# First group of a hybrid mixer: another order of weights, projections and casts

## What was changed

The plan of group 0 is reordered: v, u, ck, ga, then the small weight product (`wprep`), queries, mixing, the scores of the prompts, the transposes for group 1, and gb last. The projections v, u and ck of group 0 go over the first half of the weight for all four tiles and then over the second. gb is loaded behind all activations of group 1, into the staging of ck; the tables csk and csq and the small weights w_uqn, w_ukT and w_uqr are loaded later. VectorE casts both halves of ga. The scores of the prompts are issued for two heads at a time, the 64-row matmuls of the two heads next to each other.

```diff
-        out = [("v", 0, t) for t in range(4)] + [("u", 0, h) for h in range(4)] + [("wprep",)]
-        out += [("ck", 0, t) for t in range(4)] + [("ckr", 0), ("vr", 0), ("xsq", 1, 0), ("xsq", 1, 1)]
-        out += [("ga", 0, 0), ("ga", 0, 1), ("ga", 0, 2), ("ctq", 0), ("ga", 0, 3), ("ctk", 0), ("xsq", 1, 2),
-                ("xsq", 1, 3), ("xrs", 1), ("qr", 0, 0), ("gb", 0, 0), ("q", 0, 0), ("gb", 0, 1), ("q", 0, 1),
-                ("gb", 0, 2), ("qr", 0, 1), ("gb", 0, 3), ("mix", 0, 0), ("q", 0, 2), ("trk", 1, 0), ("mix", 0, 1),
-                ("trk", 1, 1), ("q", 0, 3), ("mix", 0, 2), ("trk", 1, 2), ("mix", 0, 3), ("trk", 1, 3)]
+        out = [("v", 0, t) for t in range(4)] + [("u", 0, h) for h in range(4)] + [("ck", 0, t) for t in range(4)]
+        out += [("ckr", 0), ("vr", 0), ("ga", 0, 0), ("ga", 0, 1), ("ga", 0, 2), ("ga", 0, 3), ("wprep",), ("ctq", 0)]
+        out += [("xsq", 1, 0), ("xsq", 1, 1), ("ctk", 0), ("q", 0, 0), ("q", 0, 1), ("qr", 0, 0), ("q", 0, 2)]
+        out += [("xsq", 1, 2), ("xsq", 1, 3), ("xrs", 1), ("q", 0, 3), ("qr", 0, 1)] + [("mix", 0, t) for t in range(4)]
+        out += [("ps", p, c, hh) for p in range(2) for c in range(2) for hh in range(2)]
+        out += [("trk", 1, q) for q in range(4)] + [("gb", 0, h) for h in range(4)]
...
-    if g == 1:
-        out += [("ps", p, c, hh) for p in range(2) for c in range(2) for hh in range(2)]
...
-                  "ga": (ada_st[6], ada_st[7]), "gb": (ada_st[0], ada_st[1])}
+                  "ga": (ada_st[6], ada_st[7]), "gb": (ada_st[4], ada_st[5])}
...
+            def first_group(key, n):
+
+                bank = [open_f((key, 0, i)) for i in range(4)]
+                for half in range(2):
+                    pe.wait_ge(*cast_done(key, half))
+                    for i in range(4):
+                        for kc in range(4 * half, 4 * half + 4):
+                            w = w_in[key][:, kc * n:(kc + 1) * n]
+                            h = hT[0][:, kc * 512:(kc + 1) * 512]
...
+                        if half == 1:
+                            ins.then_inc(F_full, 1)
...
+                    for hh in range(2):
+                        for s in range(2):
+                            k0, q0 = tok0(0, 2 * s + c), 3 * 2048 + (2 * p + hh) * 512 + s * 256
+                            pe.matmul(bank[hh][:, s * 256:(s + 1) * 256], lhsT=ckvT[:, k0:k0 + 128],
+                                      rhs=QpT[:, q0:q0 + 256], start=(s == 0), stop=False,
+                                      skip_group_check=True)
                     for s in range(2):
...
+                        for hh in range(2):
+                            ins = pe.matmul(bank[hh][:, s * 256:(s + 1) * 256],
+                                            lhsT=KrT[hh * 64:hh * 64 + 64, k0:k0 + 128],
+                                            rhs=QrU[hh * 64:hh * 64 + 64, r0:r0 + 256], start=False, stop=(s == 1),
+                                            skip_group_check=True)
...
+                    if PS_N[step] == 7:
+                        cast("gb")
...
+                    if g == 0 and t == 0:
+                        cast("ck")
                     if g == 0 and t == 3:
-                        cast("ck")
+                        cast("ga")
+                        cast("ga", 1)
...
+                    if g == 0 and t == 3:
+                        cast("gb")
...
+                    pool.wait_ge(d_win["gb"][0], 16)
+                    pool.dma_start(out=csk[:, :], in_=csk_d).then_inc(d_csk, 16)
...
-            sp.dma_start(out=w_uqr, in_=w_uqr_d).then_inc(d_uqr, 16)
             sp.wait_ge(e_ada, 2)
             load_w("v")
-            sp.dma_start(out=g_v_bc[:], in_=g_v_d.partition_broadcast(128)).then_inc(d_gv, 16)
-            sp.dma_start(out=kvg_bc[:], in_=kvg_d.partition_broadcast(128)).then_inc(d_kvg, 16)
             sp.wait_ge(e_ada, 4)
             load_w("u")
+            sp.dma_start(out=g_v_bc[:], in_=g_v_d.partition_broadcast(128)).then_inc(d_gv, 16)
+            sp.wait_ge(e_ada, 6)
+            load_w("ck")
+            sp.dma_start(out=kvg_bc[:], in_=kvg_d.partition_broadcast(128)).then_inc(d_kvg, 16)
+            sp.wait_ge(e_ada, 8)
+            load_w("ga")
             sp.dma_start(out=w_uqn_st, in_=w_uqn_d).then_inc(d_uqn, 16)
             sp.dma_start(out=w_uk_st, in_=w_ukT_d).then_inc(d_uk, 16)
-            sp.wait_ge(e_ada, 6)
-            load_w("ck")
-            sp.wait_ge(e_ada, 8)
-            load_w("ga")
+            sp.dma_start(out=w_uqr, in_=w_uqr_d).then_inc(d_uqr, 16)
             load_x(4)
             load_x(5)
-            sp.wait_ge(v_cast, 1)
-            sp.wait_ge(a_cast, 1)
-            load_w("gb")
             load_x(6)
             load_x(7)
+            sp.wait_ge(*cast_done("ck", 0))
+            sp.wait_ge(*cast_done("ck", 1))
+            load_w("gb")
```

More of the change, by code:

```diff
@@ L26 @@
 W_ORDER = ("v", "u", "ck", "ga", "gb")
+CAST_V = (("v", 0), ("u", 0), ("ck", 0), ("ga", 0), ("ga", 1), ("gb", 0))
+CAST_A = (("v", 1), ("u", 1), ("ck", 1), ("gb", 1))
 def group_plan(g):
@@ L392, in blk, with cast_done @@
             return 3 if g == 0 else g - 1
+        def cast_done(key, half):
+            if (key, half) in CAST_V:
+                return v_cast, CAST_V.index((key, half)) + 1
+            return a_cast, CAST_A.index((key, half)) + 1
         RX_N = {s: n + 1 for n, s in enumerate([s for s in PLAN_A if s[0] in ("xst", "xrs")])}
@@ L422, in need_w @@
                 if g == 0:
-                    i = W_ORDER.index(key)
-                    pe.wait_ge(v_cast, i + 1)
-                    pe.wait_ge(a_cast, i + 1)
+                    pe.wait_ge(*cast_done(key, 0))
+                    pe.wait_ge(*cast_done(key, 1))
+            def first_group(key, n):
[6 more added lines that the diff above has]
+                            h = hT[0][:, kc * 512:(kc + 1) * 512]
+                            if key == "u":
+                                ins = pe.matmul(bank[i], lhsT=w[:, i * 128:(i + 1) * 128], rhs=h, start=(kc == 0),
+                                                stop=(kc == 7))
+                            else:
+                                ins = pe.matmul(bank[i][:, 0:n], lhsT=h[:, i * 128:(i + 1) * 128], rhs=w,
+                                                start=(kc == 0), stop=(kc == 7))
+                        if half == 1:
+                            ins.then_inc(F_full, 1)
             def feature_major(step, key):
@@ L492, in tensor_program @@
                             pe.wait_ge(*tdone(("trk", g, q)))
-                    token_major(step, "v", 512)
+                    if g > 0:
+                        token_major(step, "v", 512)
+                    elif step[2] == 0:
+                        first_group("v", 512)
                 elif kind == "ck":
-                    token_major(step, "ck", 448)
+                    if step[1] > 0:
+                        token_major(step, "ck", 448)
+                    elif step[2] == 0:
+                        first_group("ck", 448)
+                elif kind == "u" and step[1] == 0:
+                    if step[2] == 0:
+                        first_group("u", 512)
                 elif kind in ("u", "ga", "gb"):
@@ L518, in tensor_program @@
                     bank = open_f(step)
+                    if g == 0 and h == 0:
+                        pe.wait_ge(*fdone(("wprep", 0)))
+                        pe.wait_ge(*fdone(("wprep", 1)))
                     pe.wait_ge(*tdone(("ctq", g)))
@@ L550, in tensor_program @@
                     ins.then_inc(F_full, 1)
-                elif kind == "ps":
-                    _, p, c, hh = step
-                    bank = open_f(step)
+                elif kind == "ps" and step[3] == 0:
+                    _, p, c, _ = step
+                    bank = [open_f(("ps", p, c, hh)) for hh in range(2)]
                     if PS_N[step] == 0:
@@ L559, in tensor_program @@
                         pe.wait_ge(*fdone(("qr", 0, 1)))
-                    h = 2 * p + hh
-                    for s in range(2):
[L562 to L569, removed]
+                    for hh in range(2):
[4 more added lines that the diff above has]
+                                      skip_group_check=True)
+                    for s in range(2):
+                        k0, r0 = tok0(0, 2 * s + c), 3 * 1024 + p * 512 + s * 256
+                        for hh in range(2):
[3 more added lines that the diff above has]
+                                            skip_group_check=True)
+                            if s == 1:
+                                ins.then_inc(F_full, 1)
                 elif kind == "ppv":
@@ L813, in scalar_program @@
                         cast("v")
-                    if g == 0 and t == 3:
+                    if g == 0 and t == 2:
                         cast("u")
@@ L835, in scalar_program @@
                     bank = fbank(step)
-                    if g == 0 and t == 2:
```

(36 more changed lines are left out.)

## The computation

```python
def _front(x, cond, ...):
    mod = jax.nn.silu(cond) @ w_ada + b_ada
    shift, scale, gate = jnp.split(mod[:, None, :], 3, axis=-1)
    h = _rmsnorm(x, norm_g) * (1 + scale) + shift
    u, v, g_a, c_q, c_kv, k_rope, g_b = _split_in(h @ w_in)
    a_out = _chunk_mlp(u, v, w_s, b_s, g_v) * jax.nn.silu(g_a)
    q = (_rmsnorm(c_q, q_norm_g) @ w_uq).reshape(B, L, MLA_HEADS, QK_NOPE + QK_ROPE)
    ckv = _rmsnorm(c_kv, kv_norm_g)
    return gate, a_out, g_b, q[..., :QK_NOPE], q[..., QK_NOPE:], ckv, k_rope
...
# prompts attend to their own context; latents attend to latents and cached context, one softmax
def _back(x, gate, a_out, attn, g_b, w_o):
    y = jnp.concatenate([a_out, attn * jax.nn.silu(g_b)], axis=-1) @ w_o
    return x + gate * y
```

## Baseline

| what | value |
|---|---|
| times of three runs | 630.81, 673.38, 691.61 us |
| profiled execution, its own time | 630.64 us |
| its span on the slowest core | 629.0 us (cores 620.3 to 629.0) |
| TensorE matmul busy | 549.0 us (87%) |
| VectorE busy | 427.7 us (68%) |
| ScalarE busy | 379.8 us (60%) |
| chain that ended last | PE 61%, DVE 10%, DMA 10%, issue 7%, ACT 5% |

### Its profile

One profiled execution on the slowest core, in us unless ns is written; L12 is line 12 of the kernel. 1 busy time (PEld: TensorE's weight loads), 2 busy tenths in 40 slices (PEclk: granted clock), 3 DMA queues, 4 the chain that ended last, 5 costly groups with the idle time before them and its releaser, 6 DMA issues.

```text
span 629.0 us, 9762 instructions; the slowest of 8 cores (620.3 to 629.0 us)
## 1 busy us (share of the span) xinstructions
PE 549.0 (87%) x2780; PEld 226.0 (36%) x2780; DVE 427.7 (68%) x583; ACT 379.8 (60%) x592; POOL 72.8 (12%) x71
## 2 busy tenths in 40 slices
PE   0136969989999999999899998899999999999995
PEld 0032424434444445444233333333333333333332
DVE  2231476195557466455577999997979889797976
ACT  3114676675484584564555766667776777677653
POOL 1333400350050050240000000000000000000000
PEclk9999979789999999999799999999999999999998
DMA  8999964050111100007770233021212112020243
GB/s 221 328 284 308 314 173 135 1 155 5 19 68 67 19 0 1 2 1 133 150 220 0 82 108 144 36 102 34 108 60 68 67 55 81 1 102 33 69 152 149
DMA packets 20050, 63.76 MB, mean 101 GB/s; under 512 B 4512, under 2 KB 5408, under 8 KB 17952
## 3 DMA queue, kind: packets, MB, share of 16 engines
q1 hardware_dynamic: 15264, 57.11, 27.2%
q0 software_dynamic: 4736, 6.03, 6.4%
HBM read 58.29 MB, written 10.88 MB: 110 GB/s over the span
## 4 chain that ended last, share of the span: by engine, by line
PE 61%; DVE 10%; DMA 10%; issue 7%; ACT 5%; SPq 4%; POOL 2%; DVEq 0%; ACTq 0%; POOLq 0%
PE p_O L645 10%; PE p_A L432 9%; PE p_A L621 8%; PE p_M L696 8%; PE p_A L625 6%; DMA s_QrR<-xs 4%; PE p_O L432 4%; DVE s_accD L1281 4%; DMA s_QrU<-w_in_u 4%; PE p_A L441 2%; POOL s_sga L1402 2%; SPq L1471 2%; PE p_M L669 2%; PE p_O L441 1%; ACT s_PT L928 1%
## 5 line engine op out<-in xcount | busy, mean ns | idle before, releaser
L928 ACT ACTIVATE s_PT<-p_A 128x1024 bf16<-128x1024 f32 x160 | 163.6, 1023 | 88.7 <-PE p_A L625 63.2
L1281 DVE TENSOR_TENSOR s_accD<-s_accD,s_PT 128x1024 f32<-128x1024 f32 x152 | 185.7, 1222 | 19.5 <-ACT s_PT L928 10.0
L645 PE MATMUL p_O<-s_PT,s_ckv_tok 128*128 128x512 bf16 x320 | 96.2, 382 | 6.8 <-ACT s_PT L928 4.5
L621 PE MATMUL p_A<-s_QpT,s_ckvT 128*128 128x512 bf16 x320 | 96.1, 382 | 1.4 <-DVE s_aout L1241 1.2
L625 PE MATMUL p_A<-s_QrR,s_KrT 64*128 64x512 bf16 x256 | 50.6, 392 | 0.0
L1083 DVE TENSOR_REDUCE s_ss<-s_sga 128x4 f32<-128x512 f32 x20 | 13.6, 684 | 51.9 <-POOL s_sga L1402 51.9
L621 PEld LDWEIGHTS p_A<-s_QpT,s_ckvT 128*128 128x128 bf16 x320 | 31.0, 98 | 40.8 <-issue 4.5
L645 PEld LDWEIGHTS p_O<-s_PT,s_ckv_tok 128*128 128x128 bf16 x320 | 25.0, 97 | 48.6 <-issue 32.6
L454 PE MATMUL p_A<-s_sc_b,s_hT 128*128 128x2 bf16 x128 | 4.5, 165 | 36.9 <-POOL s_hT L1389 21.8
L1402 POOL TENSOR_TENSOR s_sga<-s_vt 128x512 f32<-128x512 f32 x20 | 22.1, 1104 | 112.2 <-ACT s_vt L821 112.2
L625 PEld LDWEIGHTS p_A<-s_QrR,s_KrT 64*128 64x128 bf16 x256 | 12.3, 93 | 55.2 <-issue 55.2
(11 more groups left out here) (275 smaller groups left out, 854.1 us busy)
## 6 DMA issues: line engine op xcount, KB each, us to landing
s_xres<-xs SPq DMA_DIRECT2D x15, 512.0 KB, 4.0
ys<-s_yres SPq DMA_DIRECT2D x12, 512.0 KB, 2.9
s_xin<-xs SPq DMA_DIRECT2D x8, 512.0 KB, 5.0
s_wo_st<-w_o SPq DMA_DIRECT2D x8, 512.0 KB, 3.9
s_xin<-xp SPq DMA_DIRECT2D x4, 512.0 KB, 9.5
s_QpT<-w_ada SPq DMA_DIRECT2D x2, 1024.0 KB, 12.0
s_aout<-w_ada SPq DMA_DIRECT2D x2, 1024.0 KB, 17.2
s_sgb<-w_ada SPq DMA_DIRECT2D x2, 1024.0 KB, 22.1
```

Source lines behind the costliest of these rows:

```text
L621: pe.matmul(ps[:, hh * 512:(hh + 1) * 512], lhsT=ckvT[:, k0:k0 + 128], rhs=QpT[:, q0:q0 + 512], start=True, stop=False)
L645: ins = pe.matmul(psO[:, hh * 512:(hh + 1) * 512], lhsT=ckv_tok[:, c * 128:(c + 1) * 128], rhs=PT[U % 4][:, hh * 512:(hh + 1) * 512], star ...
L928: act.activation(out=PT[U % 4][:, :], in_=psA[U % 2][:, :], func=AF.Exp).then_inc(a_exp, 1)
L1281: dve.tensor_tensor(out=ad[:, :], in0=ad[:, :], in1=PT[U % 4][:, :], op=ALU.add).then_inc(v_acc, 1)
```

## Forecast, written ahead of the run

The prediction took the first group to be bound by the transfers; earlier landings, a removed wait and score pairs, less 2 to 3 us, were summed to about 12 us: 630.8 less 12 is about 619 us, range 609 to 629.

## Timing with the edit

The kernel needs nearly the same time, 0.32% more.

The changed kernel took 631.98 us against 630.59 us, medians of all runs, and a ratio of 1.0032 with the interval 1.0020 to 1.0044: slower by 0.3%, clear of the noise, and within 2%. The ratio is not the quotient of the two medians, because runs in which one die ran at a lower clock are left out of it. The gain of 12 us that was forecast did not come. The profiled execution has 630.17 us; its slowest core is core 4, with a span of 628.6 us.

What follows compares the result with a forecast made beforehand.

Steps and rivals of the forecast that it cites:

- The gain of 12 us: Whole kernel: group 1 starts about 12 us earlier, near 102 us, and nearly all of it reaches the end.
- the earlier landing of the group-1 activations: Group-1 activation tiles, loaded ahead of gb and the tables (2.75 MB, about 9 us), should land near 79 us.
- VectorE's line and the waits between halves: Group 0: open waits of half-groups at u, ck and ga, and both ga casts on VectorE, cost 2 to 3 us.
- weights that land earlier: Group 0: with the small weights loaded behind ga, v, u and ck land 1 to 3 us earlier.
- score pairs: Prompt scores of group 0: issuing them in pairs may give 1 to 2 us.
- TensorE's 5.1 us wait for the q latents: Transposed q latents: ScalarE reaches their eviction only behind its gb cast; this 5.1 us wait on TensorE goes.
- gb would fill the tail without a wait: End of group 0: gb, loaded behind the group-1 activations, fills the tail without a wait.
- what group 1 gains reaches the end: From group 1 on TensorE is the limit, so nearly all of the about 12 us reaches the end.
- The strongest way to the other side: Gaps between halves drop the clock longer and gb's casts delay group 1: some 5 us lost, 636 us; slower by over 2%: 0.09.

## Afterwards

### Why the prediction was wrong

The prediction was 619 us with 609 to 629 as its range, and 631.98 us came. The main cause of the outcome: the change brought TensorE to the end of the key transposes 5.5 us earlier, and the in-order lines of VectorE and ScalarE took this back and more. The new plan put what TensorE needs next behind what it does not need yet, and the waits for it were 16.0 us on one core against 3.9 us before in the same stretch. With nothing changed but the place of the small weight product, of the q transposes and of the scaling of v in this order, the largest of these waits (7.0 us) went away and the time fell from a ratio of 1.0032 to 0.9954, by 4.9 us. For the first wait the cause is shown by this. For the other 9 us of waits it is shown in part: the two runs that took the second wait away won 2.3 us each. No run reached the forecast; the best is 2.9 us faster than the kernel before.

What failed is the sum. It counted the earlier landing of the group-1 activations as 9 us won, although TensorE did not wait for it, and it gave VectorE's line and the waits between halves 2 to 3 us in all, where the new order alone made a wait of 7.0 us. Its terms also do not add up to its 12 us: 9 for the landing, 1 to 3 for weights that land earlier, 5.1 for the wait and 1 to 2 for the score pairs, less 2 to 3, are 13 to 17.

Point by point:

- That the group-1 activations would land near 79 us instead of 88: right, and more, they landed at 75.4. But no engine stood idle for that landing, neither before nor after. The chain of the kernel before names it, but ScalarE took the tile without standing idle in front of it; what it had stood idle for was gb, 1.0 to 3.7 us on seven of the eight cores. ScalarE's timeline of the kernel before, core 5 (s_QrR holds the activation tile; in brackets the wait ahead and what ended it):

```profile
86.84 1.91 ACT L769 ACTIVATE s_w_in_gb<-s_QpT 128x2048 bf16<-128x2048 f32 x1 [3.22 <-DMA s_QpT<-w_in_gb]
...
90.52 1.07 ACT L790 ACTIVATE s_xn<-s_QrR 128x1024 bf16<-128x1024 f32 x1
```

TensorE was full behind that, so an earlier tile alone could not bring group 1 forward. Windows of the kernel before, core 5 (length, busy time per engine, granted clock, DMA share, GB/s):

```profile
90.00:100.00 10.00, 9.70 (x35) 3.96 (x36) 5.60 (x11) 7.86 (x14) 0.00 (x0) 0.76 0.36 75
100.00:110.00 10.00, 9.91 (x78) 5.26 (x76) 5.54 (x10) 6.00 (x9) 0.00 (x0) 1.00 0.35 139
```

In the changed kernel ScalarE took the last two tiles at 88.19 us, as late as if they had landed then, because their place in its line is behind the eviction of a query.
- That TensorE's 5.1 us wait for the q latents would go: it went, but what the queries need next took its place. Before, VectorE scaled the small weights between 67 and 71 us, while it waited for ck anyway. The change moved this work to 80.7 us, into the middle of 13 us (71.4 to 84.4) in which VectorE is never idle for more than 0.2 us. Here the price of the new order failed: VectorE's line was charged for the two casts of ga alone, and its order was not followed through.
- That gb would fill the tail without a wait: it ran without one, but a tail is no place to fill. Before, the four blocks of gb stood between queries, mixing and transposes, and TensorE worked on them while VectorE and ScalarE emptied banks. Taken out from there, those banks showed as a 6.0 us wait, and gb's 6.9 us at the whole clock came on top. With gb put back between the queries and the mixing, its late load kept, that wait was gone and group 1 started 4.8 us earlier; 2.3 us of it reached the end.
- That projections gone over half by half would wait openly for the second halves of u, ck and ga: wrong on the slowest core, where TensorE was busy 9.83 of 10 us in 50 to 60 and 9.95 in 60 to 70 us.
- That score pairs give 1 to 2 us: right at the clock that they met. The stage took 6.8 us before and 5.3 us after on the same core, partly at half the clock.
- That what group 1 gains reaches the end: it did in one run and not in another. With the small weights moved, group 1 started 4.8 us earlier and the kernel ended 4.9 us earlier; with gb between queries and mixing it also started 4.8 us earlier, and the kernel ended 2.3 us earlier. The halved clock at the start of group 1 in the second may be the reason; this is not shown.
- The strongest way to the other side named a falling clock after gaps between halves, by the 0.66 of 110 to 120 us before. That row does not show a gap: TensorE was busy 10.00 us in that window and 9.91 in the one ahead of it. The clock did fall in the changed kernel, to 0.66 in 80 to 90 us, but after the waits and not between the halves, and it was not what set the end: with 32 matmuls without use put into the 7.0 us wait, the clock of that stretch was 1.00 and the ratio was 1.0041, against 1.0032 without them. The Trainium skill, "TensorE: Matmul & The Clock Gate", Part 1, says that the idle array runs at 1.2 GHz and that activity releases it to 2.4. The trace agrees, with matmuls of 512 columns 0.43 us apart after the 7.0 us wait and 0.22 in full work.

The wait in front of the scores is one for a free bank. The Trainium skill, "Trainium Kernel Development and Optimization", Best Practices, says that repeated gaps can mean that SBUF or PSUM has run out. The trace agrees in one place: at 91.2 us the six banks held two results of queries and four of the mixing, and VectorE, the engine to empty them, stood idle for 4.8 us up to 92.3 us in front of another step, the scaling of the group-1 activations.

What stays open: an order that takes both large waits away and keeps the gain. Three runs tried: moving the activations up took the second wait and gave 2.3 us, moving them up together with the small weights gave no more than that, and gb in the middle with the small weights moved gave 3.4 us, no more than the small weights alone. Each time a wait came up again at the next step of VectorE or ScalarE. VectorE's rows from the q latents to the last mixing result add up to about 20 us in one line (q and key latents 4.2, scaling of v 2.4, gating 2.5, small weights 2.8, key copies 0.7, evictions of queries 2.6, activations 2.7, mixing 2.4).

### What to carry to other kernels

An earlier landing is worth what the engine that takes the data makes of it: look whether that engine stood idle for it, follow the tile to the place in that engine's line where it is used, and sum up each engine's line in the new order, not only the engine that shows the wait. When a bottleneck in the transfers is removed, work that ran for free in the waits of a second engine can become the critical line; put first in it what another engine waits for. A projection that depends on nothing is worth most between steps that wait for evictions; at the end it covers nothing.

### What the runs showed of the hardware

64-row matmuls of two heads, issued next to each other, ran at the same time. With gb's projections put between the queries and the mixing, the score stage took 101.36 to 105.74 us at the whole clock with 0.9 us of waiting in it, 3.5 us of work for the same 32 matmuls that took 6.8 us before. TensorE's timelines, first the kernel before, then that run, both core 4:

```profile
103.42 0.27 PE L565 MATMUL p_A<-s_QpT,s_ckvT 128*128 128x256 bf16 x1
103.62 0.28 PE L567 MATMUL p_A<-s_QrU,s_KrT 64*128 64x256 bf16 x1
103.83 0.28 PE L565 MATMUL p_A<-s_QpT,s_ckvT 128*128 128x256 bf16 x1
...
101.36 0.38 PE L600 MATMUL p_A<-s_QpT,s_ckvT 128*128 128x256 bf16 x2
101.58 0.38 PE L600 MATMUL p_O<-s_QpT,s_ckvT 128*128 128x256 bf16 x2
101.89 0.28 PE L606 MATMUL p_A<-s_QrU,s_KrT 64*128 64x256 bf16 x1
101.90 0.28 PE L606 MATMUL p_O<-s_QrU,s_KrT 64*128 64x256 bf16 x1
...
102.22 0.39 PE L600 MATMUL p_O<-s_QpT,s_ckvT 128*128 128x256 bf16 x2
```

The pairing is the smaller part of this. Before, 128-row and 64-row matmuls alternated and each started 0.21 us after the last; in the new order matmuls of one kind start 0.11 us apart, and each change of kind costs about 0.1 us more. An estimate from these starts: 24 changes fewer are 2.4 us and 8 pairs at the same time 0.9 us, 3.3 us together; no run separates the two. The changed kernel got only half of it, at the halved clock for a part of the stage.

Keeping the clock whole did not pay by itself: matmuls without use in a wait brought 0.66 back to 1.00 and left the time as it was within the noise (ratio 1.0041 against 1.0032), since TensorE then waited as long for VectorE.
